# Early weights on ScalarE: half of slot one, slots two and three; slot one's load ahead of x's last even tile; the norm's product one GEMM later

## The chip, the cores and the metric

The kernel runs on one core of a Trainium2 chip. The metric is the device time of one execution in microseconds (us); lower is better. The engines are TensorE (PE in the profile), VectorE (DVE), ScalarE (ACT), GpSimd (POOL) and SyncE (SP), which here only issues transfers.

## What is computed

Two blocks run one after the other on x of 512 tokens by 1024 channels, all in float32. The first holds two layers; the start of the first layer is what the change touches.

```python
for l in range(2):
    h = rmsnorm(x, attn_norm[l])
    (q, kc, vc, ksl, vsl, kwn, vwn, gts, gq, gk, gv, ga, gr, uv) = split_columns(h @ w_in[l])
    o_nsa, o_gla, o_sg = nsa_mixer(...), gla_mixer(...), spatial_gating(...)
    x = x + concatenate([o_nsa, o_gla, o_sg]) @ w_out[l]
    h = rmsnorm(x, ffn_norm[l])
    x = x + (silu(h @ w_gate[l]) * (h @ w_up[l])) @ w_down[l]
x = rmsnorm(x, final_norm)
# then one more block: modulated norm, 8192 input columns, a gated recurrence,
# neighbourhood attention, two output products, a final norm
```

## The kernel before, in words

**Products in three parts.** Every float32 GEMM is made of three products of rounded parts: activations' high part by weights' high part (line 454), activations' low part by weights' high part (457), activations' high part by weights' low part (458). One GEMM of a column tile has eight k-tiles, so 24 matmuls of 128x512.

**Weight slots.** The weights come as a stream of slots, each 128x1024 float32 (512 KB), through a ring of four (`raw`). SyncE loads them. In the first layer slot 0 belongs to the tile `gate`, slot 1 to `gk`, slot 2 to `gq`, slot 3 to `gv0`, slot 4 to `gv1`, slot 5 to `ksl` (the list `ORDER`; its entries that begin with L are other products). For each slot GpSimd makes the high part `w_hi` (a rounding copy, line 2314 in this stage, in two halves of 128x512) and the low part `w_lo` (raw minus high, line 2321, in four quarters of 128x256; slot 0 in two halves). It raises `split_done` once per slot, and TensorE waits for that before the first product of the slot. Late in the kernel seven slots (`BY_ACT`) have their high part from ScalarE (line 1385) and GpSimd makes only the low one.

**The opening.** SyncE's queue holds slot 0, x's even tiles 0, 2, 4, 6 (line 2395), slots 1 to 3 (line 2397), then two constant tables; ScalarE's queue holds x's odd tiles. TensorE runs 26 warm-up matmuls (line 500) before slot 0 is ready. ScalarE makes the high part of each of x's eight tiles (`a_hi`, line 1088), VectorE the low part (`a_lo`, line 1613); the GEMM of `gate` takes them tile by tile. The norm's divisor is not applied to the inputs but where a GEMM's result leaves PSUM. So beside the GEMMs ScalarE squares the eight tiles (line 1094), VectorE adds the squares in three steps of 2048, 1024 and 512 columns (lines 1640 and 1642), TensorE sums over partitions with a product by ones (`stats`, line 481, placed behind the GEMM of `gk`, `ORDER[1]`), ScalarE takes the logarithm (line 1060) and the exponential (line 1097), and VectorE then evicts `gate`, `gk` (line 1721) and `gq` (line 1719), in that order.

**What stands behind the GEMM of `gq`.** `steps()` hangs a tile's further work two GEMMs behind its own. Behind `gq` stands `further("gate")`: TensorE waits until VectorE has evicted `gate`, then makes the product `z` (line 495) and four transposes (line 518), and goes on with the GEMM of `gv0`. Behind `gv1` stand the first 32 small products of the gated linear attention (line 581), then the GEMM of `ksl`.

Of the kernel before, what the change touches and what calls it, by code (L numbers as in the profile page):

```python
# [7 lines left out]
KT = D // P  # L8
# [27 lines left out]

ORDER = ["gate", "gk", "gq", "gv0", "LB", "gv1", "L7", "ksl", "L0", "vsl", "L1", "kwn", "L2", "vwn", "L3", "kc", "L4",
         "vc", "L5", "q0", "L6", "q1", "Og", "CK0", "q2", "Nh", "CK1", "q3", "NK", "CV0", "sv0", "CV1"]

MIDWAY = {"kwn": 0, "kc": 1, "q0": 2}  # L40

# [16 lines left out]
HIGH_AT = (0, 2, 4, 6, 7)  # L58
# [93 lines left out]
def build(nc, a_x, a_w, a_cmp, a_mod, a_c, a_const, a_misc, a_vec, a_rgw, a_rpb, a_out):  # L152
    F32, F32R, U32 = mybir.dt.float32, mybir.dt.float32r, mybir.dt.uint32
    ALU, ACT, AX = mybir.AluOpType, mybir.ActivationFunctionType, mybir.AxisListType
    PLAN = stream_plan()
    SLOTS = len(PLAN)
    RING = 4
    assert SLOTS % RING == 2
    BY_ACT = [PLAN.index(("in2", 0)) + n for n in range(4, 11)]
    ctx = ExitStack()  # L160
    with ctx:
        place = [0]
# [232 lines left out]
        high_ok = Signal("high_ok")  # L395
# [35 lines left out]
        def _(pe):  # L431
# [70 lines left out]
            for l in range(DEPTH):  # L502
# [132 lines left out]
                for name, late in STEPS:  # L635
                    if name == ORDER[0]:
                        gemm((l, name), 0, a_hi, a_lo, fresh=0)
                        if l:
                            stats((l, "ss"))
                    elif name[0] == "C":  # L640
                        key, values_, half = (l, name[:2]), name[1] == "V", int(name[2])
                        if half == 0:
                            if claim(key, 7):
                                pe.wait_ge(*room(key))
                            pe.wait_ge(spans_ok.sem, spans_ok.seen_by("pe"))
                        pe.wait_ge(cmp_in[half], 16 * (2 * l + values_ + 1))
                        for k in range(CMP_K // 2):
                            for m in range(2):
                                ins = nc.tensor.matmul(PS[HD * m:HD * m + 2 * NC, 7, 0:P], X[values_][:, CMP_K // 2 * half + k, :],
                                                       cmp_w[half][:, CMP_K // 2 * m + k, :], start=half == 0 and k == 0,  # L650
                                                       stop=half == 1 and k == CMP_K // 2 - 1)
                        if half == 0:
                            ins.then_inc(cmp_used, 1)
                        else:
                            ins.then_inc(filling(key)[0], 1)
                    elif name[0] == "L":
                        if name != "LB":
                            level_products(int(name[1]))
                    elif name == "Og":
                        gla_values()  # L660
                    elif name == "Nh":
                        gla_norms()
                    elif name == "NK":
                        hidden_turned(0, (aux_bank(), aux_bank()))
                    else:
                        gemm((l, name), aux_bank(), a_hi, a_lo, midway=MIDWAY.get(name))
                        if l == 0 and name == ORDER[1]:
                            stats((l, "ss"))
                    for was in late:
                        further(was)  # L670
# [377 lines left out]
        def _(act):  # L1048
            A = nc.scalar.activation

            def load_ln():

                A(warm[:, :], epst[:, 0:1], ACT.Ln).then_inc(act_chain.sem, 1)
                act.wait_ge(act_chain.sem, act_chain.raised())

            def inverse_rms(key, n, dst=None, src=None):
                load_ln()
                act.wait_ge(*filling(key))
                d = rstd[:, :] if dst is None else dst
                A(d, PS[:, 7, :] if src is None else src, ACT.Ln, scale=1.0 / n, bias=epst[:, 0:1])\  # L1060
                    .then_inc(emptied(key), 1)
                act.wait_ge(*emptying(key))
# [18 lines left out]
            for l in range(DEPTH):  # L1081
                gain = v_("g_attn")[:, l * KT:(l + 1) * KT]
                for k in range(KT):
# [6 lines left out]
                    if l:  # L1090
                        square(k)
                if l == 0:
                    for k in range(KT):
                        A(work[:, k, :], x[:, k, :], ACT.Square).then_inc(squares.sem, 1)
                        act.wait_ge(squares.sem, squares.raised())
                inverse_rms((l, "ss"), D)
                A(rstd[:, :], rstd[:, :], ACT.Exp, scale=-0.5).then_inc(rstd_ok.sem, 1)
                act.wait_ge(rstd_ok.sem, rstd_ok.raised())
# [276 lines left out]
                        A(f_hi[:, f, :], work[:, 4 + f % 2, :], ACT.Copy).then_inc(h_hi.sem, 1)  # L1375
                        act.wait_ge(h_hi.sem, h_hi.raised())

            def high_part(n):

                act.wait_ge(raw_in[n % RING], 16 * (n // RING + 1))
                act.wait_ge(slot_used, n - RING + 1)
                A(w_hi[:, n % RING, :, :], raw[:, n % RING, :, :], ACT.Copy).then_inc(high_ok.sem, 1)  # L1385
                act.wait_ge(high_ok.sem, high_ok.raised())

            act.wait_ge(gain_ok.sem, gain_ok.seen_by("act"))
            for k in range(KT):
                act.wait_ge(*emptying((DEPTH - 1, "d", FCH - 1, k)))  # L1390
# [12 lines left out]
            for k in range(KT):  # L1403
                act.wait_ge(to_act.sem, to_act.seen_by("act"))
                A(b_hi[:, k, :], xc[:, k, :], A_ID, bias=modv[:, k:k + 1]).then_inc(h_hi.sem, 1)
                act.wait_ge(h_hi.sem, h_hi.raised())
                if k in (2, 6):
                    high_part(BY_ACT[(2, 6).index(k)])
            act.wait_ge(pad_ok.sem, pad_ok.seen_by("act"))
            for m in range(KT):  # L1410
                row = padded[m % 2]
                if m < EARLY:
                    act.wait_ge(*emptying(("xa", m)))
                    A(row[:, 2:S + 2], row[:, 2:S + 2], A_ID, bias=shifted[:, m:m + 1]).then_inc(act_chain.sem, 1)
                    act.wait_ge(act_chain.sem, act_chain.raised())
                else:
                    act.wait_ge(conv_ok.sem, m - 1)
                    act.wait_ge(*filling(("xa", m)))
                    A(row[:, 2:S + 2], PS[:, m % 4, :], ACT.Copy).then_inc(emptied(("xa", m)), 1)
                    act.wait_ge(*emptying(("xa", m)))  # L1420
                A(xc[:, m, :], row[:, 0:S], A_ID, scale=v_("conv_w")[:, m:m + 1], bias=v_("conv_b")[:, m:m + 1])\
                    .then_inc(conv_begun.sem, 1)
                act.wait_ge(conv_begun.sem, conv_begun.raised())
                if m in HIGH_AT:
                    high_part(BY_ACT[2 + HIGH_AT.index(m)])
            inverse_rms(("n1",), D)
            A(rstd[:, :], rstd[:, :], ACT.Exp, scale=-0.5).then_inc(rstd_ok.sem, 1)
            act.wait_ge(rstd_ok.sem, rstd_ok.raised())
# [859 lines left out]
        def _(pool):  # L2288
# [11 lines left out]
            def split(n, hi_parts, lo_parts, by_constant):  # L2300

                r = n % RING
                pool.wait_ge(raw_in[r], 16 * (n // RING + 1))
                if n >= RING:
                    pool.wait_ge(slot_used, n - RING + 1)
                each, per = 8 // hi_parts, lo_parts // hi_parts
                if n in BY_ACT:
                    pool.wait_ge(high_ok.sem, high_ok.seen_by("pool"))
                for h in range(hi_parts):
                    k = slice(h * each, (h + 1) * each)  # L2310
                    if n in BY_ACT:
                        pass
                    elif by_constant:
                        G.tensor_scalar(w_hi[:, r, k, :], raw[:, r, k, :], 1.0, None, ALU.mult).then_inc(pool_chain, 1)  # L2314
                    else:
                        G.tensor_tensor(w_hi[:, r, k, :], raw[:, r, k, :], ones[:, k, :], ALU.mult).then_inc(pool_chain, 1)  # L2316
                    if n not in BY_ACT:
                        pool.wait_ge(pool_chain, counted())
                    for q in range(h * per, (h + 1) * per):
                        k = slice(q * 8 // lo_parts, (q + 1) * 8 // lo_parts)  # L2320
                        ins = G.tensor_tensor(w_lo[:, r, k, :], raw[:, r, k, :], w_hi[:, r, k, :].bitcast(F32), ALU.subtract)  # L2321
                        if q < lo_parts - 1:
                            ins.then_inc(pool_chain, 1)
                            pool.wait_ge(pool_chain, counted())
                ins.then_inc(split_done, 1)
# [66 lines left out]
        def _(sp):  # L2392
            sp.dma_start(raw[:, 0, :, :], w_sl[0]).then_inc(raw_in[0], 16)
            for k in range(0, KT, 2):
                sp.dma_start(x[:, k, :], a_x[:, k, :]).then_inc(x_in[k], 16)
            for r in range(1, RING):
                sp.dma_start(raw[:, r, :, :], w_sl[r]).then_inc(raw_in[r], 16)
            sp.dma_start(misc[:, :], a_misc[0]).then_inc(misc_in, 16)
            sp.dma_start(const[:, HEAD:], a_const[:, HEAD:]).then_inc(const_in, 16)
# [214 lines left out]
```

## Time and profile before

| | |
|---|---|
| median of 3 runs | 1901.14 us |
| lowest and highest | 1900.07 and 1902.33 us |
| the profiled execution's own time | 1899.84 us |
| its span in the trace | 1897.4 us |
| TensorE busy | 1839.0 us |
| GpSimd busy | 1533.0 us |
| VectorE busy | 1118.9 us |
| ScalarE busy | 660.1 us |

The span is measured from the first to the last recorded instruction; the execution's own time has 2.4 us around it. Times of single instructions below are microseconds from the span's start. A timeline row gives start, duration, engine, line, operation, written and read tiles, shapes and count, and in brackets the idle time of the engine before it with what ended it. A row with a count over one covers a run of equal instructions, with the gaps between them.

### The profile page before, as it was taken

Reading aid. Unit: us, or ns where it says so; the run is one execution under the profiler, and the core shown is the slowest. Engines: PE = TensorE matmul, PEld = TensorE weight load, DVE = VectorE, ACT = ScalarE, POOL = GpSimd, SP = SyncE. Lnnn points to the kernel's source line nnn. Section 1 sums busy time; section 2 is a strip of 40 time slices with the busy share of each in tenths; the row PEclk is TensorE's granted clock in tenths of the full one; section 3 lists DMA queues with packets and bytes.
Section 4 is the critical chain, followed back from the end, with each engine's and each line's share of the span. In section 5 each row is a group of like instructions: output and inputs, shape, how many; then the busy total and the mean of one; then the engine's idle time right before and its main releaser. Section 6 shows DMA issues by size and latency. Waiting matters only on the chain.

```text
span 1897.4 us, 28094 instructions
## 1 busy us (share of the span) xinstructions
PE 1839.0 (97%) x10354; PEld 1460.4 (77%) x10354; DVE 1118.9 (59%) x1627; ACT 660.1 (35%) x1146; POOL 1533.0 (81%) x1093
## 2 busy tenths in 40 slices
PE   8998899999999999988999999999999999999997
PEld 6776678888888877765878888888877777778885
DVE  5678865574366456888546415767846667650342
ACT  5256552110011233766321001123556665640112
POOL 8993559997888898715998888888799999689994
PEclk9999999999999999999999999999999999999999
DMA  5241013443244223300234333442223323223231
GB/s 199 81 154 46 13 59 117 130 136 100 92 134 130 89 79 103 121 12 23 83 107 139 117 100 111 143 119 83 84 84 87 101 83 95 82 73 106 89 97 48
DMA packets 68691, 182.53 MB, mean 96 GB/s; under 512 B 23889, under 2 KB 24145, under 8 KB 68433
## 3 DMA queue, kind: packets, MB, share of 16 engines
q1 hardware_dynamic: 60480, 154.48, 26.4%
q10 hardware_dynamic: 8080, 26.32, 4.3%
q8 instruction: 82, 1.34, 0.3%
q14 instruction: 49, 0.39, 0.1%
HBM read 178.67 MB, written 2.10 MB: 95 GB/s over the span
## 4 chain that ended last, share of the span: by engine, by line
PE 78%; POOL 7%; DVE 7%; issue 4%; ACT 3%; DMA 0%; SPq 0%; POOLq 0%; DVEq 0%; ACTq 0%
PE PS L454 23%; PE PS L457 22%; PE PS L458 22%; POOL w_lo L2321 3%; POOL w_hi L2314 2%; POOL w_hi L2316 2%; DVE work L1883 1%; PE PS L993 1%; ACT work L1278 1%; ACT work L1300 1%; PE PS L742 1%; PE PS L690 1%; DVE PS L1838 1%; PE PS L586 1%; PE PS L914 1%
## 5 line engine op out<-in xcount | busy, mean ns | idle before, releaser
L2321 POOL TENSOR_TENSOR w_lo<-raw,w_hi 128x256 fp32r<-128x256 f32 (+2 forms) x606 | 789.7, 1303 | 64.9 <-ACT w_hi L1385 16.8
L454 PE MATMUL PS<-a_hi,w_hi 128*128 128x512 f32 x1168 | 462.7, 396 | 4.8 <-POOL w_lo L2321 4.5
L2314 POOL TENSOR_SCALAR w_hi<-raw 128x512 fp32r<-128x512 f32 x226 | 372.3, 1647 | 103.0 <-PE PS L454 87.4
L457 PE MATMUL PS<-a_lo,w_hi 128*128 128x512 f32 x1168 | 455.4, 390 | 0.0
L458 PE MATMUL PS<-a_hi,w_lo 128*128 128x512 f32 x1168 | 455.3, 390 | 0.0
L2316 POOL TENSOR_TENSOR w_hi<-raw,const 128x1024 fp32r<-128x1024 f32 (+1 forms) x192 | 340.0, 1771 | 100.5 <-PE PS L454 94.4
L454 PEld LDWEIGHTS PS<-a_hi,w_hi 128*128 128x128 f32 x1168 | 219.5, 188 | 64.4 <-issue 12.4
L458 PEld LDWEIGHTS PS<-a_hi,w_lo 128*128 128x128 f32 x1168 | 219.5, 188 | 46.4
L457 PEld LDWEIGHTS PS<-a_lo,w_hi 128*128 128x128 f32 x1168 | 219.8, 188 | 44.5 <-issue 0.7
L454 PE MATMUL PS<-b_hi,w_hi 128*128 128x512 f32 x552 | 222.2, 403 | 3.4 <-ACT zs L1458 2.9
L457 PE MATMUL PS<-b_lo,w_hi 128*128 128x512 f32 x552 | 215.2, 390 | 0.0
L458 PE MATMUL PS<-b_hi,w_lo 128*128 128x512 f32 x552 | 214.8, 389 | 0.0
L1999 DVE TENSOR_TENSOR work<-PS,rstd 128x512 f32<-128x512 f32 x88 | 60.9, 692 | 148.4 <-PE PS L458 143.1
L454 PE MATMUL PS<-f_hi,w_hi 128*128 128x512 f32 x352 | 136.9, 389 | 0.0
L457 PE MATMUL PS<-f_lo,w_hi 128*128 128x512 f32 x352 | 136.9, 389 | 0.0
L458 PE MATMUL PS<-f_hi,w_lo 128*128 128x512 f32 x352 | 136.9, 389 | 0.0
L1372 ACT ACTIVATE work<-work 128x512 f32<-128x512 f32 x44 | 27.9, 633 | 313.5 <-DVE small L2003 313.4
L454 PEld LDWEIGHTS PS<-b_hi,w_hi 128*128 128x128 f32 x552 | 103.6, 188 | 33.2 <-issue 7.4
L458 PEld LDWEIGHTS PS<-b_hi,w_lo 128*128 128x128 f32 x552 | 103.7, 188 | 22.0
L457 PEld LDWEIGHTS PS<-b_lo,w_hi 128*128 128x128 f32 x552 | 103.6, 188 | 21.9 <-issue 1.9
L2010 DVE TENSOR_TENSOR f_lo<-work,f_hi 128x512 fp32r<-128x512 f32 x44 | 85.6, 1946 | 36.5 <-ACT f_hi L1375 36.5
L2057 DVE TENSOR_TENSOR x<-PS,x 128x512 f32<-128x512 f32 x32 | 22.1, 692 | 139.4 <-PE PS L458 139.2
(343 smaller groups left out, 2686.6 us busy)
## 6 DMA issues: line engine op xcount, KB each, us to landing
raw<-weights SPq DMA_DIRECT2D x278, 512.0 KB, 3.6
work<-mod_w ACTq DMA_DIRECT2D x24, 512.0 KB, 3.5
work<-cmp_w ACTq DMA_DIRECT2D x4, 1024.0 KB, 7.2
proj<-cmp_w ACTq DMA_DIRECT2D x4, 1024.0 KB, 5.6
bias<-rpb SPq DMA_DIRECT2D x256, 12.0 KB
rgw<-rgw ACTq DMA_DIRECT2D x8, 256.0 KB, 2.7
out<-xc SPq DMA_DIRECT2D x8, 256.0 KB, 2.6
const<-const SPq DMA_DIRECT2D x1, 1436.5 KB, 15.2
```

The lines of the kernel that those rows point to most:

```text
L454: ins = nc.tensor.matmul(out, wh, hi, start=start, stop=False)
L457: nc.tensor.matmul(out, wh, lo, start=False, stop=False)
L458: return nc.tensor.matmul(out, wl, hi, start=False, stop=stop)
L586: ins = nc.tensor.matmul(out, level[lv % 3][r, c], later_halves(level[lv % 3][r, c], half), start=True, stop=True, tile_position=(GDK * h, 0))
L690: nc.tensor.matmul(PS[:, 2 * br + hh, 0:w], proj[p0:p0 + HD, j, i * P:(i + 1) * P], keys[p0:p0 + HD, br, int(g != hh), 0:w], start=True, s ...
L1372: A(work[:, f % 2, :], work[:, f % 2, :], ACT.Silu).then_inc(to_dve.sem, 1)
L1999: TT(work[:, w0 + f % 2, :], PS[:, b0 + f % 2, :], rstd[:, :], ALU.mult)\
L2010: TT(f_lo[:, f, :], work[:, 4 + f % 2, :], f_hi[:, f, :].bitcast(F32), ALU.subtract)\
L2057: TT(x[:, m, :], PS[:, uses[key][0], :], x[:, m, :], ALU.add).then_inc(emptied(key), 1)
L2314: G.tensor_scalar(w_hi[:, r, k, :], raw[:, r, k, :], 1.0, None, ALU.mult).then_inc(pool_chain, 1)
L2316: G.tensor_tensor(w_hi[:, r, k, :], raw[:, r, k, :], ones[:, k, :], ALU.mult).then_inc(pool_chain, 1)
L2321: ins = G.tensor_tensor(w_lo[:, r, k, :], raw[:, r, k, :], w_hi[:, r, k, :].bitcast(F32), ALU.subtract)
```

## The change

SyncE issues slot 1's load ahead of x's tile 6. ScalarE makes, behind the eight high parts of x, the high part of the second half of slot 1 (128x512), then the eight squares, then the high parts of slots 2 and 3 (128x1024 each), then the logarithm and exponential as before. GpSimd makes of slot 1 the high part of the first half alone, and of slots 2 and 3 none; it waits on `high_ok` for ScalarE's parts. TensorE's product by ones moves from behind the GEMM of `gk` (`ORDER[1]`) to behind the GEMM of `gq` (`ORDER[2]`), ahead of what `steps()` hangs there. The seven late slots keep their places.

```diff
+HIGH_EARLY = (2, 3)
...
-    BY_ACT = [PLAN.index(("in2", 0)) + n for n in range(4, 11)]
+    BY_ACT = list(HIGH_EARLY) + [PLAN.index(("in2", 0)) + n for n in range(4, 11)]
...
                         gemm((l, name), aux_bank(), a_hi, a_lo, midway=MIDWAY.get(name))
-                        if l == 0 and name == ORDER[1]:
+                        if l == 0 and name == ORDER[2]:
                             stats((l, "ss"))
                     for was in late:
                         further(was)
...
+            def high_part(n, k=slice(0, KT)):
+
+                act.wait_ge(raw_in[n % RING], 16 * (n // RING + 1))
+                if n >= RING:
+                    act.wait_ge(slot_used, n - RING + 1)
+                A(w_hi[:, n % RING, k, :], raw[:, n % RING, k, :], ACT.Copy).then_inc(high_ok.sem, 1)
+                act.wait_ge(high_ok.sem, high_ok.raised())
...
                 if l == 0:
+                    high_part(1, slice(KT // 2, KT))
                     for k in range(KT):
                         A(work[:, k, :], x[:, k, :], ACT.Square).then_inc(squares.sem, 1)
                         act.wait_ge(squares.sem, squares.raised())
+                if l == 0:
+                    for n in HIGH_EARLY:
+                        high_part(n)
                 inverse_rms((l, "ss"), D)
...
                     if n in BY_ACT:
                         pass
+                    elif n == 1 and h == 1:
+                        pool.wait_ge(high_ok.sem, high_ok.seen_by("pool"))
                     elif by_constant:
...
-                    if n not in BY_ACT:
+                    if n not in BY_ACT and (n, h) != (1, 1):
                         pool.wait_ge(pool_chain, counted())
...
             for k in range(0, KT, 2):
+                if k == KT - 2:
+                    sp.dma_start(raw[:, 1, :, :], w_sl[1]).then_inc(raw_in[1], 16)
                 sp.dma_start(x[:, k, :], a_x[:, k, :]).then_inc(x_in[k], 16)
-            for r in range(1, RING):
+            for r in range(2, RING):
                 sp.dma_start(raw[:, r, :, :], w_sl[r]).then_inc(raw_in[r], 16)
```

## Rows read from the trace of the kernel before

**Rows 1.** The page's first part: busy time, share of the span, instructions.

```profile
PE 1839.0 (97%) x10354; PEld 1460.4 (77%) x10354; DVE 1118.9 (59%) x1627; ACT 660.1 (35%) x1146; POOL 1533.0 (81%) x1093
```

**Rows 2.** TensorE's waits, whole span: engine line, releaser: total us, times, longest.

```profile
PE PS L454 <- POOL w_lo L2321: 4.5, 5, 2.0
```

**Rows 3.** Chain that ended last, opening: start, us, what.

```profile
2.60 0.44 SPq L2395
3.08 9.03 DMA raw<-weights
...
47.22 0.81 POOL w_lo L2321
48.16 0.47 PE PS L454
```

**Rows 4.** Timeline of TensorE, 11 to 49 us.

```profile
11.13 0.47 PE L454 MATMUL PS<-a_hi,w_hi 128*128 128x512 f32 x1 [1.28 <-POOL w_lo L2321]
...
17.12 0.40 PE L458 MATMUL PS<-a_hi,w_lo 128*128 128x512 f32 x1
19.52 0.80 PE L454 MATMUL PS<-a_hi,w_hi 128*128 128x512 f32 x1 [2.00 <-POOL w_lo L2321]
...
26.57 1.02 PE L481 MATMUL PS<-tmp,const 128*128 128x512 f32 x2
28.17 0.50 PE L454 MATMUL PS<-a_hi,w_hi 128*128 128x512 f32 x1 [0.58 <-POOL w_lo L2321]
...
33.88 0.69 PE L495 MATMUL PS<-proj,misc 16*128 16x512 f32 x1
...
34.93 0.50 PE L454 MATMUL PS<-a_hi,w_hi 128*128 128x512 f32 x1
...
40.90 0.47 PE L454 MATMUL PS<-a_hi,w_hi 128*128 128x512 f32 x1 [0.24 <-POOL w_lo L2321]
...
48.16 0.47 PE L454 MATMUL PS<-a_hi,w_hi 128*128 128x512 f32 x1 [0.43 <-POOL w_lo L2321]
```

**Rows 5.** Timeline of GpSimd, 12 to 29 us.

```profile
12.27 1.49 POOL L2314 TENSOR_SCALAR w_hi<-raw 128x512 fp32r<-128x512 f32 x1 [1.28 <-DMA raw<-weights]
13.84 2.10 POOL L2321 TENSOR_TENSOR w_lo<-raw,w_hi 128x256 fp32r<-128x256 f32 x2
...
19.43 3.53 POOL L2314 TENSOR_SCALAR w_hi<-raw 128x512 fp32r<-128x512 f32 x1
23.04 1.88 POOL L2321 TENSOR_TENSOR w_lo<-raw,w_hi 128x256 fp32r<-128x256 f32 x2
25.01 1.49 POOL L2314 TENSOR_SCALAR w_hi<-raw 128x512 fp32r<-128x512 f32 x1
26.59 1.53 POOL L2321 TENSOR_TENSOR w_lo<-raw,w_hi 128x256 fp32r<-128x256 f32 x2
```

**Rows 6.** Timeline of ScalarE, 7 to 30 us.

```profile
7.46 6.02 ACT L1088 ACTIVATE a_hi<-x,vec 128x512 fp32r<-128x512 f32 x8
13.51 5.28 ACT L1094 ACTIVATE work<-x 128x512 f32<-128x512 f32 x8
```

**Rows 7.** One line of ScalarE: min/median/max ns, first and last start.

```profile
L1385 ACT ACTIVATE w_hi<-raw x7: 1060/1063/1066, 1324.0 to 1360.6; 128x1024 fp32r<-128x1024 f32 x7
```

**Rows 8.** Transfers issued from 3.0 to 3.1 us: size, us to landing.

```profile
x<-x_t SPq DMA_DIRECT2D x1, 256.0 KB, 7.6
```

**Rows 9.** VectorE's groups by form, 18 to 25 us: busy, mean ns, idle before.

```profile
L1640 DVE TENSOR_TENSOR work<-work 128x2048 f32<-128x2048 f32 x1 | 2.7, 2719 | 2.4 <-ACT work L1094 2.4
L1640 DVE TENSOR_TENSOR work<-work 128x1024 f32<-128x1024 f32 x1 | 1.5, 1514 | 0.0
L1642 DVE TENSOR_TENSOR tmp<-work 128x512 f32<-128x512 f32 x1 | 1.1, 1139 | 0.0
```

**Rows 10.** Timeline of VectorE, evictions behind the norm.

```profile
30.41 1.42 DVE L1721 TENSOR_TENSOR proj<-PS,rstd 128x512 f32<-128x512 f32 x2 [6.08 <-ACT rstd L1097]
```

**Rows 11.** One stretch: us, busy (x) of PE, PEld, DVE, ACT, POOL; PEclk, DMA, GB/s.

```profile
20.00:21.00 1.00, 1.00 (x4) 0.71 (x4) 1.00 (x1) 0.29 (x2) 1.00 (x1) 0.50 0.98 307
```

More of the change, by code:

```diff
@@ L1376, in _ @@
                         act.wait_ge(h_hi.sem, h_hi.raised())
[L1381 to L1386, printed above, removed]
             act.wait_ge(gain_ok.sem, gain_ok.seen_by("act"))
@@ L1407, in _ @@
                 if k in (2, 6):
-                    high_part(BY_ACT[(2, 6).index(k)])
+                    high_part(BY_ACT[len(HIGH_EARLY) + (2, 6).index(k)])
             act.wait_ge(pad_ok.sem, pad_ok.seen_by("act"))
@@ L1424, in _ @@
                 if m in HIGH_AT:
-                    high_part(BY_ACT[2 + HIGH_AT.index(m)])
+                    high_part(BY_ACT[len(HIGH_EARLY) + 2 + HIGH_AT.index(m)])
             inverse_rms(("n1",), D)
```

## The prediction, made before the changed kernel was run

> **What bounds the kernel now.** I read the page's busy shares first: TensorE is busy 97% of the span [rows 1], so time can only come from its waits or its slow stretches. The waits of TensorE come next: for GpSimd it waits five times, 4.5 us in all, in the whole kernel [rows 2]. The timeline shows where: 1.28, 2.00, 0.58, 0.24 and 0.43 us, ahead of slots 0, 1, 2, 4 and 5 [rows 4]. These five make up the 4.5, so behind 48.16 us the weights are never late again. The chain of waits says the same: from slot 1's transfer at 3.08 us it runs through GpSimd until 47.22 us, then through TensorE [rows 3]. A microsecond moved at 48.16 us should therefore reach the end. Only the opening is at stake, and the question is when the GEMM of `ksl` (slot 5) starts.
>
> **Slot one.** GpSimd is free at 12.27 - 1.28 = 10.99 us and waits for the transfer [rows 5], which lands at 3.08 + 9.03 = 12.11 [rows 3]. In the new order it takes tile 6's place in SyncE's queue; tile 6 was issued at 2.60 [rows 3] and landed 7.6 later, at 10.2 [rows 8], with half of slot one's bytes. I take 11.0 to 11.5 for slot one, while tile 6 lands where slot one did, near 12.1, since the bytes in the queue up to there are the same. ScalarE needs tile 6 for its seventh copy: eight take 6.02 from 7.46, so 7.46 + 6 x 0.75 = 11.98 [rows 6]. That slips about 0.15 us. The copies end near 13.65. Behind them comes the half copy of slot one; eight squares of the same shape take 5.28, so 0.66 [rows 6], and it ends at 14.3. GpSimd makes its own half (1.49) and two low quarters (2.10) [rows 5] until 14.6 to 15.1, so it does not wait for ScalarE, and the other two low quarters (1.53 to 2.10) end slot one at 16.1 to 17.2 instead of 19.46. TensorE ends the GEMM of `gate` at 17.12 + 0.40 = 17.5 [rows 4] and goes straight on: the 2.00 us wait goes, and so does what follows it. From 19.52 to the product by ones at 26.57 the GEMM of `gk` took 7.05 us; that of `gq` took 33.88 - 28.17 = 5.71 [rows 4]. The difference, 1.34, is the half clock (1.2 GHz, granted 0.50) in which TensorE ran after that wait [rows 11]; behind the 1.28 us wait at 11.13 the first product took 0.47, against 0.80 here [rows 4]. So `gk` should end at 17.5 + 5.7 = 23.2 instead of 26.57. Whether the transfer is early decides little: slot one is ready before 17.5 either way.
>
> **Slot two.** ScalarE squares from 14.3 to 14.3 + 5.28 = 19.6, and only then copies slot two, 1.06 for 1024 columns [rows 7], until 20.7; GpSimd, done with slot one by 17.2, stands still for 3.5 us or more. Its four low quarters are two pairs of 1.53 undisturbed, 3.06 [rows 5]. But VectorE's three additions start at the same time, at 19.7. In the trace of before the same additions, 2.72, 1.51 and 1.14 long [rows 9], lay over GpSimd's work: the high half at 19.43 took 3.53 against 1.49, the next pair 1.88 against 1.53 [rows 5]; together 2.39 us lost. Not disturbed at all, slot two is ready at 20.7 + 3.06 = 23.8; if all of the additions (5.37) lie ahead of it, at 19.7 + 5.37 + 3.06 = 28.1. I take the loss that the row shows for these additions: 23.8 + 2.4 = 26.2. So the GEMM of `gq` starts at about 26.25 instead of 28.17, 1.9 us earlier, after a wait of 3 us.
>
> The Trainium skill, SBUF — State Buffer, "Who interferes with whom", has ScalarE never waiting on another engine, while a VectorE operation with two SBUF inputs and a GpSimd operation that reads SBUF exclude each other, whichever starts first, for its whole length. Taking turns in that way from 19.7 on would make slot two ready near 26.6 by an estimate; the trace agrees for the low quarters, less so for the addition of 1024 columns, which took only 1.51 with the high half beside it.
>
> **The product by ones.** Here is the price. In the kernel before it starts at 26.57, VectorE starts to evict at 30.41 [rows 4, 10], and the GEMM of `gq` covers that; `further("gate")` at 33.88 finds `gate` long evicted. Moved behind `gq`, it has nothing between itself and `further("gate")`, which waits for that eviction. From product to eviction 30.41 - 26.57 = 3.84, the first of two evictions 1.42 / 2 = 0.71 [rows 10], a handover of 0.1: 4.65 us from the end of `gq` to `z`, of which 1.02 is the product itself [rows 4] and 3.6 is a new wait. Queued behind it on TensorE are `z`, the transposes and all further GEMMs; VectorE's decay chain waits for `z`. The additions are done well before, near 25.
>
> **The sum at full clock.** `gq` from 26.25 to 31.95, `z` at 36.6 against 33.88: 2.7 us later. GpSimd is then far ahead (slot three ready near 29.5, about 6.3 us a slot after that), so the waits of 0.24 and 0.43 go: -0.7. The GEMM of `ksl` is 2.0 us later.
>
> **The clock.** Waits of 3.0 us (ahead of `gq`) and 3.6 us (ahead of `z`) are both longer than the 2.00 us behind which the half clock was granted. Each may cost nothing or 1.34 us, by the row; for the first I take 1.34, for the second 0.9, as part of the slow stretch would fall on the wait itself and on small products. Sum: 2.0 + 1.3 + 0.9 = **4.2 us later**. By the Trainium skill, TensorE: Matmul & The Clock Gate, "HAM oscillation — how this bites in real kernels", idle time between bursts brings the half clock back again and again. The trace agrees at 19.52, not at 11.13.
>
> **From the profile to the median.** The profiled execution took 1899.84, of which 1897.4 is span; it lies 1.3 under the median. The change moves the span alone: 1901.14 + 4.2 = 1905.3 us. What this kernel's measurement can tell from no change is about 0.2%, 3.8 us.
>
> **The rivals.**
> - *One or both half clocks fail to appear.* The slow stretch depends on how the wait falls in time, as 1.28 and 2.00 us show. Then +2.0 to +3.3: 1903.1 to 1904.5. Chance 0.25.
> - *Not slower: the low parts of slot two are not held up.* Place: GpSimd at 20.7 to 24. The addition of 1024 columns and the high half did run partly together. Slot two ready at 23.8 shortens the wait ahead of `gq` to 0.6 us, like the 0.58 at 28.17 that cost no clock: `gq` ends at 29.55, `z` at 34.2, +0.3, less 0.7, plus 0 to 1.3 behind `z`: -0.4 to +0.9, so 1900.7 to 1902.0. It decides from slot two being ready by 24.2 us. If it were ready before `gk` ends, at 23.2, the sum would be -1.0; a gain of 3.8 us needs `gq` to start before `gk` ends. Against it are the 3.53 and the 1.88. Chance 0.15.
> - *Worse: ScalarE is late from the start.* Tile 6 lands more than 12.1, because slot one's 512 KB go ahead of it while ScalarE's own queue shares the transfers. Each microsecond there goes through copies, squares, slot two's high part and the additions to `gq`, all in a row: one later makes 1906.3. Or the start of the attention chain meets a new wait. 1906 to 1908.5. Chance 0.12.
> - *Elsewhere faster,* by something no row here shows: 0.03.
>
> **How the numbers follow.** The forecast, both stalls with both half clocks, 1904.5 to 1906, has 0.45. The range leaves out the lower half of the not-slower case, the upper part of the worse one and the last: **1901.2 to 1907.8**. Slower by over 0.2% (above 1904.9): most of the forecast and the worse case, 0.50; within 0.2%: the rest of these, the first rival and the second, 0.46; faster 0.04.
>
> **What would show it.** Right: `gk` starts near 17.5 with no wait; the first pair of slot two's low quarters ends after 22.5; TensorE waits about 3 us for GpSimd ahead of `gq`, then over 3 us for VectorE ahead of `z`; granted clock 0.50 behind each; no wait for GpSimd behind that; `ksl` near 52.4. Wrong: `gq` starting before 24.2 us, `z` before 34, or a step between 53 and 130 us in which the delay shrinks, which would mean that VectorE's chain and not TensorE's carries the time there.

## The result and the profile after

The changed kernel takes 1906.78 us, against 1901.12 of the kernel before: 5.7 us longer, ratio 1.0029 with a 95% interval of [1.0021, 1.0037]. The execution in its trace took 1909.82, the longest of eleven (1903.34 to 1909.82); its span is 1907.4 us. One of the eleven runs of the kernel before took 2614.41 us; without it their median would be 1900.73. Two lines were added above TensorE's, so its GEMM lines are now 456, 459 and 460, the product by ones 483, `z` 497.

The waits of TensorE in the first 60 us come first (engine line, releaser: total us, times, longest). The row of [rows 2] had 4.5 us in five waits for GpSimd.

```profile
PE PS L497 <- DVE proj L1725: 3.6, 1, 3.6
PE PS L456 <- POOL w_lo L2327: 2.7, 2, 2.4
```

The waits for GpSimd shrank by 1.8 us, and a wait of 3.6 us for VectorE's eviction of `gate`, which had not been there, came ahead of `z`. The timeline of TensorE from 17 to 56 us places them (start, us, engine, line, operation; in brackets the idle time and what ended it).

```profile
17.31 0.50 PE L456 MATMUL PS<-a_hi,w_hi 128*128 128x512 f32 x1 [0.18 <-DVE a_lo L1617]
...
18.11 0.40 PE L456 MATMUL PS<-a_hi,w_hi 128*128 128x512 f32 x1
...
26.17 0.50 PE L456 MATMUL PS<-a_hi,w_hi 128*128 128x512 f32 x1 [2.44 <-POOL w_lo L2327]
...
33.36 1.02 PE L483 MATMUL PS<-tmp,const 128*128 128x512 f32 x2
37.94 1.22 PE L497 MATMUL PS<-proj,misc 16*128 16x512 f32 x1 [3.56 <-DVE proj L1725]
...
52.94 1.17 PE L583 MATMUL PS<-proj 32*128 32x128 f32 x32
54.04 0.50 PE L456 MATMUL PS<-a_hi,w_hi 128*128 128x512 f32 x1
```

`gk` starts at 18.11 with no wait, where it started at 19.52 [rows 4]; `gq` at 26.17 instead of 28.17. So far the change gains 2 us. Then `z` comes at 37.94 instead of 33.88, and `ksl`, the GEMM behind the 32 small products, at 54.04 instead of 48.16: 5.9 us late. Two stretches of the window view show the clock there (us, busy of PE, PEld, DVE, ACT and POOL, granted clock, DMA share, GB/s).

```profile
27.00:30.00 3.00, 3.00 (x9) 2.33 (x8) 0.00 (x0) 0.00 (x0) 2.84 (x4) 0.50 0.56 175
...
38.00:44.00 6.00, 6.00 (x16) 3.64 (x17) 2.06 (x3) 3.75 (x5) 5.67 (x6) 0.50 0.24 86
```

Behind the first wait TensorE ran at 1.2 GHz for about 3 us, behind the second for 6. The rows of GpSimd, ScalarE and VectorE show why slot two is not earlier, and what `z` waits for.

```profile
12.31 4.39 POOL L2327 TENSOR_TENSOR w_lo<-raw,w_hi 128x256 fp32r<-128x256 f32 x4
...
20.77 5.35 POOL L2327 TENSOR_TENSOR w_lo<-raw,w_hi 128x256 fp32r<-128x256 f32 x4 [4.06 <-ACT w_hi L1058]
...
14.26 5.27 ACT L1105 ACTIVATE work<-x 128x512 f32<-128x512 f32 x8
19.56 2.16 ACT L1058 ACTIVATE w_hi<-raw 128x1024 fp32r<-128x1024 f32 x2
34.48 0.69 ACT L1070 ACTIVATE rstd<-PS,epst 128x512 f32<-128x512 f32 x1 [11.24 <-PE PS L483]
...
37.19 1.42 DVE L1725 TENSOR_TENSOR proj<-PS,rstd 128x512 f32<-128x512 f32 x2 [12.46 <-ACT rstd L1111]
```

GpSimd stands still for 4.06 us until ScalarE has gone through its squares and made slot two's high part. Then its four low quarters take 5.35 us instead of two undisturbed pairs of 1.53 [rows 5].

### The profile page after: what moved, and what is told of

Same layout as the page of the kernel before. It is cut to its first block, busy times and chain, and to the rows that moved or that the text cites. A ratio compares the mean times of both kernels' runs of the same rounds, so it can differ in the third digit from the quotient of the medians.

```text
span 1907.4 us, 28098 instructions
## 1 busy us (share of the span) xinstructions
PE 1848.6 (97%) x10354; PEld 1465.5 (77%) x10354; DVE 1118.4 (59%) x1627; ACT 662.8 (35%) x1149; POOL 1522.7 (80%) x1088
## 3 DMA queue, kind: packets, MB, share of 16 engines
q8 instruction: 82, 1.34, 0.3%
## 4 chain that ended last, share of the span: by engine, by line
PE 82%; POOL 6%; DVE 5%; issue 3%; ACT 3%; DMA 1%; ACTq 0%; POOLq 0%; DVEq 0%
PE PS L456 24%; PE PS L459 23%; PE PS L460 23%; POOL w_lo L2327 3%; POOL w_hi L2322 2%; DVE work L1887 1%; PE PS L995 1%; PE PS L692 1%; ACT work L1292 1%; PE PS L744 1%; POOL w_hi L2320 1%; ACT work L1314 1%; PE PS L916 1%; DVE PS L1842 1%; PE PS L588 1%
## 5 line engine op out<-in xcount | busy, mean ns | idle before, releaser
L2320 POOL TENSOR_SCALAR w_hi<-raw 128x512 fp32r<-128x512 f32 x221 | 360.6, 1632 | 119.7 <-PE PS L456 105.5
```

## The experiments

Theory A: the delay is the product by ones with nothing behind it to cover its chain, and the half clock behind the new waits. Theory B: moving high parts to ScalarE costs time by itself, the product's place little. `ksl` is the start of slot five's GEMM in each trace, against 48.16 before; the last two columns are the median against the kernel before of the same runs.

| kernel | `ksl` starts | against before, us | ratio, 95% interval |
|---|---|---|---|
| the change | 54.04 | +5.7 | 1.0029 [1.0021, 1.0037] |
| e1, product later alone | 55.79 | +7.2 | 1.0037 [1.0024, 1.0051] |
| e2, product back behind `gk` | 45.86 | -3.8 | 0.9981 [0.9972, 0.9990] |
| e3, both waits filled | 49.92 | +0.5 | 1.0006 [0.9997, 1.0015] |
| e4, two additions out | 50.78 | +0.9 | 1.0005 [0.9996, 1.0014] |
| e5, load order back | 53.94 | +5.5 | 1.0028 [1.0016, 1.0039] |
| e6, product inside `gq`, slot two first | 44.36 | -5.1 | 0.9973 [0.9964, 0.9982] |
| e7, half of slot one alone | 46.20 | -2.7 | 0.9989 [0.9980, 0.9998] |
| e8, slots two and three alone | 45.02 | -3.4 | 0.9982 [0.9973, 0.9991] |
| e9, product inside `gq` alone | 48.92 | -0.6 | 0.9996 [0.9987, 1.0005] |
| e10, slot two first alone | 47.52 | -1.9 | 0.9988 [0.9979, 0.9997] |

The medians lie 0.2 to 1.7 us lower than `ksl` says. The trace of before is of an execution of 1899.84, 1.3 under its median, which would explain most of that. In e3, e6, e7 and e9 the span of the trace differs from before's by what `ksl` says, +1.9, -3.8, -2.0 and +0.7 us; in the other traces 1.2 to 4.1 us are added behind `ksl`.

**The product's place, from both sides.** e1 makes this one edit in the kernel before:

```diff
-                        if l == 0 and name == ORDER[1]:
+                        if l == 0 and name == ORDER[2]:
                             stats((l, "ss"))
```

> The kernel before with one edit: the product by ones moves from behind the GEMM of gk to behind the GEMM of gq. Theory A (the product's place makes the delay): the GEMM of gq still starts at 28.2 and ends at 33.7, then 4.6 us pass to z, at 38.2 instead of 33.88; the two waits for GpSimd behind it (0.24, 0.43) go; the half clock behind the new wait of 3.6 us adds 0 to 2.5. Sum +3.7 to +6.2 us on the kernel before. Theory B (the high parts on ScalarE make the delay, the product's place costs little): below +1 us.

Measured: +7.2 us, above the range's end of 6.2. Its timeline of TensorE:

```profile
19.70 0.50 PE L454 MATMUL PS<-a_hi,w_hi 128*128 128x512 f32 x1 [1.99 <-POOL w_lo L2321]
...
28.33 0.80 PE L454 MATMUL PS<-a_hi,w_hi 128*128 128x512 f32 x1 [2.88 <-POOL w_lo L2321]
...
35.45 1.02 PE L481 MATMUL PS<-tmp,const 128*128 128x512 f32 x2
40.03 1.22 PE L495 MATMUL PS<-proj,misc 16*128 16x512 f32 x1 [3.56 <-DVE proj L1721]
```

From product to `z` pass 4.58 us, as in the changed kernel. What I had left out: with the product gone from behind `gk`, the wait ahead of `gq` grows to 2.88 us, the clock is halved behind it, and `gq` takes 7.12 us.

e2 makes the reverse edit in the changed kernel.

> The changed kernel with the product by ones back behind the GEMM of gk. Theory A: gk ends at 23.4, the product waits for the additions until 24.7 and ends at 25.8, gq starts at 26.2 when slot two is ready and ends at 31.9; gate is evicted by then, so z starts at 32 instead of 33.88 and no wait for GpSimd follows: -2.6 us on the kernel before, -1.1 if the wait of 1.3 us brings the half clock. Theory B: slot two late because its high part stands behind the squares, so +1 us or more whatever the product's place.

Measured: -3.8 us, faster than before and more than the -2.6 expected; `ksl` comes 2.3 earlier in its trace. The rows of TensorE:

```profile
25.55 1.13 PE L483 MATMUL PS<-tmp,const 128*128 128x512 f32 x2 [1.87 <-DVE tmp L1646]
26.93 0.50 PE L456 MATMUL PS<-a_hi,w_hi 128*128 128x512 f32 x1 [0.25 <-POOL w_lo L2327]
...
32.60 0.69 PE L497 MATMUL PS<-proj,misc 16*128 16x512 f32 x1
```

The product waits 1.87 us for the additions, but `z` follows `gq` without a wait. Theory B has fallen: the early high parts gain, and one line of the change turns that into a loss. The same line is worth 9.5 us between e2 and the change, and 7.2 between before and e1.

**The clock.** e3 lets TensorE work through both waits of the changed kernel:

```diff
+                def fill(count):
+                    for n in range(count):
+                        nc.tensor.matmul(PS[:, 6, :], a_hi[:, 0, 0:P], a_hi[:, 0, :], start=True, stop=True)
...
+                        if l == 0 and name == ORDER[2]:
+                            fill(10)
                         gemm((l, name), aux_bank(), a_hi, a_lo, midway=MIDWAY.get(name))
                         if l == 0 and name == ORDER[2]:
                             stats((l, "ss"))
+                            fill(15)
```

> The changed kernel with 10 products into an unused PSUM bank ahead of the GEMM of gq and 15 ahead of z, so that TensorE works through both waits, with results that nobody reads. If the half clock behind the waits costs what the trace of the changed kernel shows (1.5 in gq, about 2.5 behind z), granted clock stays 1.00 in the opening and the time is +1.5 to +2.5 us on the kernel before. If the clock isn't the cause of that part: +5 to +6, as the changed kernel.

Measured: +0.5 us, 1.0 under the expected range; its trace says +1.8 at `ksl`, inside it. Two rows of the window view, with the granted clock behind the five engines' busy times:

```profile
27.00:37.00 10.00, 9.88 (x45) 7.46 (x44) 1.07 (x2) 3.04 (x5) 9.35 (x11) 1.00 0.36 108
38.00:44.00 6.00, 6.00 (x28) 4.91 (x27) 1.21 (x3) 5.87 (x8) 5.59 (x7) 1.00 0.21 67
```

And three of the timeline of TensorE:

```profile
26.47 0.50 PE L456 MATMUL PS<-a_hi,w_hi 128*128 128x512 f32 x1 [0.79 <-POOL w_lo L2335]
...
32.06 1.02 PE L483 MATMUL PS<-tmp,const 128*128 128x512 f32 x2
36.65 0.69 PE L497 MATMUL PS<-proj,misc 16*128 16x512 f32 x1
```

`gq` takes 5.59 us instead of 7.19, and `ksl` follows `z` by 13.3 instead of 16.1. The product is 4.59 us from `z`, as before: the stall stands, only the clock is saved. By the traces the half clock cost 1.6 + 2.8 = 4.4 us of the opening, by the medians 5.2. It is the larger part of the loss.

**Slot two's low parts.** e4 leaves out two of VectorE's three additions:

```diff
-                    for half in (4, 2):
-                        TT(work[:, 0:half, :], work[:, 0:half, :], work[:, half:2 * half, :], ALU.add).then_inc(dve_chain.sem, 1)
-                        dve.wait_ge(dve_chain.sem, dve_chain.raised())
```

> The changed kernel without VectorE's additions of 2048 and 1024 columns: the norm's sum takes two of the eight tiles of squares, so what is computed differs. If these additions hold up GpSimd's low parts: slot two's four quarters take 3.1 instead of 5.4 us, gq starts at 23.9 instead of 26.17, with a wait of 0.5 us and no half clock ahead of it; with the wait ahead of z as in the changed kernel the time is -0.5 to +2.2 us on the kernel before. If GpSimd is slow there for another reason: gq at 26 and +5 to +6 us.

Measured: +0.9 us. GpSimd's and TensorE's rows:

```profile
20.90 3.19 POOL L2324 TENSOR_TENSOR w_lo<-raw,w_hi 128x256 fp32r<-128x256 f32 x4 [3.97 <-ACT w_hi L1058]
...
24.14 0.50 PE L456 MATMUL PS<-a_hi,w_hi 128*128 128x512 f32 x1 [0.20 <-POOL w_lo L2324]
```

The four quarters take 3.19 us instead of 5.35, so the additions held GpSimd up for 2.2. The Trainium skill, SBUF — State Buffer, "Who interferes with whom", says that a VectorE instruction with two SBUF inputs contends with a GpSimd instruction that reads SBUF; these 2.2 us agree. The stall ahead of `z` and its half clock remain, and the kernel is no faster than before.

**The parts that were moved early.** e5 puts slot one's load behind x's tile 6 again.

> The changed kernel with slot one's load behind x's tile 6 again, as before the change. If slot one's landing decides nothing (it is ready before the GEMM of gate ends, at 17.5, either way): within 1 us of the changed kernel, so +4.5 to +6.5 on the kernel before. If the early load is what brings gk forward: slot one ready 1 us later than in the changed kernel, gk after 18 us, and 1 us more at the end.

Measured: +5.5 us, `ksl` 0.1 earlier than in the changed kernel; slot one is 0.4 us late there, and nothing follows from it.

```profile
18.11 0.50 PE L456 MATMUL PS<-a_hi,w_hi 128*128 128x512 f32 x1 [0.44 <-POOL w_lo L2327]
...
26.14 0.50 PE L456 MATMUL PS<-a_hi,w_hi 128*128 128x512 f32 x1 [2.31 <-POOL w_lo L2327]
```

e7 keeps the load order and the half of slot one (`HIGH_EARLY = ()`), e8 slots two and three; both have the product behind `gk`.

> Of the change only the load order and the second half of slot one on ScalarE; slots two and three wholly by GpSimd, product by ones behind gk. If slot two's two high halves on GpSimd (3 us, one of them held up by the additions) are worth no more than the wait for ScalarE's squares (4.06 us in the changed kernel): slot two ready at 25.4 to 26, gq at 26, and the time is like that with slots two and three on ScalarE, -2.5 to -4 us on the kernel before; slot four is then ready near 38 and may bring one wait of up to 0.5. If moving slots two and three to ScalarE is what gains: 0 to -1.5.

> Of the change only slots two and three on ScalarE; slot one wholly by GpSimd in the old load order, product by ones behind gk. gk starts at 19.5 as in the kernel before, behind a wait of 2 us and with the half clock, and the product ends at 27.6; slot two is ready near 25, so gq starts at 27.7 instead of 28.17 and the waits of 0.24 and 0.43 go: -0.7 to -1.5 us on the kernel before. If these two slots carry the gain: -2.5 or more.

Measured: -2.7 and -3.4 us. By its median e7 meets the first of its expectations; by its trace (-2.0 at `ksl`) it lies between the two. The one wait for GpSimd that I had allowed ahead of slot four came ahead of slot five, 0.60 us at `ksl`. e8 is 2 us better than the first of its expectations. In its trace the half clock that I had counted on did not come, so `gk` ended at 25.29 instead of 26.57; the number of the second expectation is met, but with this in it, so the run does not settle how much slots two and three carry. First e7, then e8:

```profile
25.46 1.12 PE L483 MATMUL PS<-tmp,const 128*128 128x512 f32 x2 [2.14 <-DVE tmp L1646]
...
46.20 0.47 PE L456 MATMUL PS<-a_hi,w_hi 128*128 128x512 f32 x1 [0.60 <-POOL w_lo L2327]
```

```profile
19.72 0.50 PE L456 MATMUL PS<-a_hi,w_hi 128*128 128x512 f32 x1 [1.98 <-POOL w_lo L2324]
...
25.29 1.02 PE L483 MATMUL PS<-tmp,const 128*128 128x512 f32 x2
```

The parts do not add up: -2.7 and -3.4 alone, -3.8 together in e2. In e2, e7 and e8 the product stands at 25.55, 25.46 and 25.29 us. In e2 and e7 it waits for the additions, whose end is set by the squares and not by weights; in e8 `gk` itself ends there.

**A version that beats both.** So the product must neither wait for the additions ahead of `gq` nor be left without cover behind it. e6 puts it inside `gq`, behind the fourth of eight k-tiles, and makes slot two's high part ahead of the squares, so that `gq` can start at once:

```diff
+                    if half is not None and k == n // 2 - 1:
+                        half()
...
-                        gemm((l, name), aux_bank(), a_hi, a_lo, midway=MIDWAY.get(name))
-                        if l == 0 and name == ORDER[2]:
-                            stats((l, "ss"))
+                        gemm((l, name), aux_bank(), a_hi, a_lo, midway=MIDWAY.get(name),
+                             half=(lambda: stats((l, "ss"))) if l == 0 and name == ORDER[2] else None)
...
                     high_part(1, slice(KT // 2, KT))
+                    high_part(HIGH_EARLY[0])
                     for k in range(KT):
                         A(work[:, k, :], x[:, k, :], ACT.Square).then_inc(squares.sem, 1)
...
-                    for n in HIGH_EARLY:
+                    for n in HIGH_EARLY[1:]:
                         high_part(n)
```

> The changed kernel with two edits: ScalarE makes slot two's high part ahead of the squares, and the product by ones stands in the middle of the GEMM of gq, behind its fourth k-tile. If the two stalls are the product's place and slot two's late high part: slot two ready near 20, gq starts right behind gk at 23.4 with no wait, the product waits little for the additions (done at 25.6), z follows 4.65 us behind the product's start at 26, so near 30.8, with a wait under 1.5 us; ksl at 44 to 44.5 instead of 48.16: -3.5 to -4.5 us on the kernel before, and no half clock before 100 us. If GpSimd or ScalarE is late for another reason: no better than the kernel with the product behind gk, -3.8 measured.

Measured: -5.1 us, 1896.35 against 1901.47, more than the -4.5 expected, with `ksl` inside the range. Its median is the lowest of all; its interval overlaps those of e2, e8 and others.

```profile
26.51 1.02 PE L485 MATMUL PS<-tmp,const 128*128 128x512 f32 x2
...
31.09 0.69 PE L499 MATMUL PS<-proj,misc 16*128 16x512 f32 x1 [0.80 <-DVE proj L1727]
...
44.36 0.50 PE L456 MATMUL PS<-a_hi,w_hi 128*128 128x512 f32 x1
```

The chain from product to `z` is still 4.58 us; half of `gq` covers all but 0.80 of it. The granted clock from 20 to 44 us is 1.00. e9 has the product inside `gq` and slot two behind the squares; e10 has slot two first and the product behind `gk`.

> One of the two edits of the kernel with the product inside gq: product by ones behind gq's fourth k-tile, ScalarE's order as in the changed kernel. If slot two's late high part is the second stall on its own: slot two ready at 26.1, gq starts there behind a wait of 2.4 us with the half clock, the product at 29.6 or later, gq ends at 34, gate is evicted by then, ksl at 46.4 to 47.9 instead of 48.16: -0.3 to -1.8 us on the kernel before. If the product's place alone makes the loss: -4 or better, as with both edits (-5.1 measured).

> The other edit: slot two's high part ahead of the squares, product by ones behind gk. If the additions bound what follows gk (product at 25.5 in the kernel with the product back behind gk): squares and additions end 1.1 later, product at 26.2 to 26.7 behind a wait of 3 us, gq behind it at 27.5, with 0 to 1.5 us for the half clock: ksl at 46.4 to 48, -0.2 to -1.8 us on the kernel before, worse than -3.8 of the product behind gk with slot two behind the squares. If slot two's readiness is what bounds gq there: better than -3.8.

Measured: -0.6 and -1.9 us. The first lies in its expected range by the median, but its `ksl` is 1.0 later than the 47.9 allowed, with a wait of 0.83 us ahead of `z` that I had not counted; the second is 0.1 past its range. In e9 slot two is the stall (2.77 us, then the half clock), in e10 the additions (2.64 us, then the half clock): first e9, then e10.

```profile
26.62 0.69 PE L456 MATMUL PS<-a_hi,w_hi 128*128 128x512 f32 x1 [2.77 <-POOL w_lo L2328]
```

```profile
26.11 1.13 PE L483 MATMUL PS<-tmp,const 128*128 128x512 f32 x2 [2.64 <-DVE tmp L1647]
```

Each edit alone leaves one of the two stalls; only both remove both.

## Why the prediction was right, and which terms were mis-sized

- **What bounds the kernel: right.** All the weights' waits were in the opening, and the shift at `ksl` (+5.9) reached the end: the median moved by 5.7. The delay does not shrink between 53 and 130 us, the sign that I had named against it: the GEMM that starts at 129.30 in before starts at 135.55.
- **Slot one: right, but 0.6 us later than predicted.** `gk` starts at 18.11 instead of 17.5, with no wait. `gate` ends later: its last k-tile begins at 17.31, behind VectorE's low part, where in before its very last product began at 17.12 [rows 4]. GpSimd, which had stood still for 1.28 us in that time [rows 5], now works beside VectorE. e5, where GpSimd again waits (1.57 us) for the transfer, bears this out: VectorE's eight low parts take 8.17 us in before, 8.94 in the change and 8.30 in e5.

```profile
8.33 8.17 DVE L1613 SCALAR_TENSOR_TENSOR a_lo<-x,vec,a_hi 128x512 fp32r<-128x512 f32 x8 [5.32 <-ACT a_hi L1088]
8.32 8.94 DVE L1617 SCALAR_TENSOR_TENSOR a_lo<-x,vec,a_hi 128x512 fp32r<-128x512 f32 x8 [5.31 <-ACT a_hi L1098]
8.35 8.30 DVE L1617 SCALAR_TENSOR_TENSOR a_lo<-x,vec,a_hi 128x512 fp32r<-128x512 f32 x8 [5.35 <-ACT a_hi L1098]
```

So the early load undoes its own gain: in e5 slot one is late, in the change `gate` is, and `gk` starts at 18.11 in both. It cost nothing, since `gk` ends at about 23.7, ahead of slot two.
- **The load's place decides little: right** (e5, 0.2 us between medians).
- **Slot two: right.** Predicted ready at 26.2 and `gq` at 26.25; measured 26.17. The 2.4 us that the rows gave for the additions measured 2.2 in e4, although the rows were mostly of a rounding copy and here the low quarters were held up.
- **The product by ones: right.** Predicted 4.65 us from product to `z` and a wait of 3.6; measured 4.58 and 3.56 (3.83 from the product to the eviction, 0.75 from there to `z`). e1 and e2 show it from both sides.
- **The half clock: the term that was mis-sized.** I took 1.34 and 0.9, together 2.24. In the changed kernel `gq` took 7.19 us instead of 5.71, and `z` to `ksl` 16.10 instead of 14.28 although 0.67 of waits were gone: 1.48 and 2.49, together 3.97. I had bounded each by 1.34, the loss in `gk` of before, where the half clock lasted one short stretch; behind `z` it lasted 6 us. The 1.7 us by which I took too little are the whole of the 1.6 by which `ksl` came later than the 52.4 forecast; the other terms came out 0.1 better. The rival in which a half clock fails to appear did not come in this trace.
- **That the range held is in part luck.** 1906.78 lies above the 1904.5 to 1906 of the forecast, and even with 1.34 us for each half clock the sum would have been 1905.8. It lies in the 1906 to 1908.5 of the rival in which ScalarE is late from the start. That mechanism did not come: ScalarE's squares began at 14.26, where I had 14.3. The range reached high enough for another reason than the one that filled it.
- **The rival that it might not be slower did not come.** In the changed kernel the low parts were held up. e4 takes away what holds them up, and `gq` starts at 24.14; I had said -0.4 to +0.9 us for that. The median says +0.9, but the trace +2.6 at `ksl`, with a longer half clock behind `z` than I had allowed.

The trace of the changed kernel is 10.0 us longer than that of before, not 5.9. The other 4 us come later in that one execution, and the largest part of it is the clock again: at the same point of the second block TensorE waits 2.93 us in the one and 2.91 in the other, and the first product behind it takes 0.80 in the changed kernel and 0.50 before (granted clock 0.55 from 1677 to 1683 us in the one, 1.00 from 1669.5 to 1676 in the other). Up to there the changed kernel is 7.3 us behind; the next GEMM starts at 1682.60 against 1672.61, 10.0 behind. First the changed kernel, then before:

```profile
1676.56 0.80 PE L456 MATMUL PS<-b_hi,w_hi 128*128 128x512 f32 x1 [2.93 <-ACT zs L1462]
```

```profile
1669.27 0.50 PE L454 MATMUL PS<-b_hi,w_hi 128*128 128x512 f32 x1 [2.91 <-ACT zs L1458]
```

Whether the change makes such stretches likelier there, or this execution merely had them, no run settles.

## What to carry to other kernels

When a step is moved, look at what stands directly behind its new place: a product that feeds a chain through three engines needs work between itself and the first instruction that waits for the chain's end. Work taken off a busy engine gains only up to the next thing that is late, here VectorE's additions, so each stall must be asked for separately, and parts that gain alone do not add. A stall of TensorE is priced with the slow stretch that may follow it: here the two stretches cost 4 to 5 us, and the change without its one bad line gained 3.8.

## What the runs showed of the hardware that was not expected

- **The same wait brings the half clock or not.** Behind a wait of 2.00 us at 19.52 TensorE ran at 1.2 GHz in before [rows 4, 11]; behind 1.99 in e1 and 1.98 in e8, at the same place of the same work, the first product took 0.50 and the clock stayed at 2.4 GHz (granted 1.00 from 20 to 22 us in both). e1 is the kernel before up to there, so before need not lose the 1.34 us of this stretch in every execution. Waits of 2.31 and more in the opening all brought it (the change, e1, e4, e5, e9, e10), those of 1.87 and 2.14 in e2 and e7 did not (granted 1.00 from 27 to 30 us). The length alone does not decide: in the second block a wait of 2.91 us did not bring it in before, and 2.93 did in the change.
- **The half clock lasts longer behind one wait than behind another.** Behind the wait ahead of `gq` it lasted about 3 us in the change, behind the 3.56 us ahead of `z`, with the small products that follow, some 6. An earlier stretch is not needed for that: e4 has none, and the same 6 us (window view, half clock in all of it):

```profile
35.00:41.00 6.00, 6.00 (x13) 3.80 (x12) 1.44 (x2) 4.46 (x7) 5.62 (x6) 0.50 0.24 85
```

- **Filling both waits with products that nobody reads kept the granted clock at 1.00** and saved 5.2 us by the medians (e3 against the change).
